# A gated state-space and SwiGLU block on 8 cores: 17 convolution tiles computed by VectorE, and padded copies written by ScalarE

## The diff under test

Of the 55 items of chunks 11 to 21, 17 are convolved by VectorE: group 2 of all eleven chunks and group 4 of the six odd ones. Each is one multiplication by a tap's weight into an f32 tile and six multiply-adds, each waiting for the one before; TensorE does no convolution for them. The padded copies of all 55 items are written by ScalarE, for the 17 into two tiles of their own. ScalarE applies SiLU to an item of TensorE one item later, and to one of VectorE four items later, out of SBUF. The waits on buffers follow. The eighth adaLN column piece waits for VectorE's use of the piece before.

```diff
--- before.py
+++ after.py
@@ -199,6 +199,8 @@
         dg = [M.alloc([7, 128], BF16) for _ in range(3)]
         padl = [M.alloc([8, 70], BF16) for _ in range(2)]
         padc = M.alloc([CT + 6], BF16)
+        padv = [M.alloc([8, 70], BF16) for _ in range(2)]
+        accv = [M.alloc([8, 64], F32) for _ in range(2)]
         junkx = Arena(arena, off_xbcBC, base=off_zcm).alloc([D], BF16)
 
         ME = Arena(arena, off_xbcc, base=off_xbcBC)
@@ -307,7 +309,9 @@
         diag = signal("dve_diag")
         proj = signal("pe_proj")
         conv = signal("pe_conv")
-        pad_v = signal("dve_pad")
+        padded = signal("act_pad")
+        padz = signal("dve_pads")
+        tap = signal("dve_tap")
         pevac_v = signal("dve_proj_out")
         pevac_a = signal("act_proj_out")
 
@@ -401,6 +405,9 @@
         items += [(c, g) for c in chunks[5:] for g in range(5)]
         z_cols = {2: slice(0, 512), 3: slice(512, 768)}
         conv_items = [n for n, (c, g) in enumerate(items) if 8 <= c < 22]
+
+        by_dve = [n for n in conv_items if n >= 15 and (items[n][1] == 2 or (items[n][1] == 4 and items[n][0] % 2 == 1))]
+        by_pe = [n for n in conv_items if n not in by_dve]
 
         late = {n: c - 14 for n, (c, g) in enumerate(items) if c >= 14 and c < 22 and g == 4}
         dft_at = items.index((2, 0)) + 3
@@ -654,7 +661,8 @@
             sp_rows(sp)
             sp.wait_ge(*modv.at(11))
             sp.wait_ge(*pevac_a.at(22, 4))
-            sp.wait_ge(*pevac_v.at(21, 4))
+            sp.wait_ge(*tap.at(by_dve[-1], 6))
+            sp.wait_ge(*padded.at(21, 4))
             sp_over(sp, "proj")
             sp_decay_const(sp)
             sp.wait_ge(*xtok_a.at(16))
@@ -704,6 +712,8 @@
                 for k in range(8):
                     ins = pe.matmul(PB(4 + q % 2), lhsT=scB[:, k, :], rhs=wa2[q % 2][:, k, :], start=(k == 0), stop=(k == 7))
             else:
+                if t == 8:
+                    pe.wait_ge(*modv.at(7))
                 ins = pe_ada_cols(pe, wa2[q % 2], PB(6), 8 * (t - 6))
             ins.then_inc(*ada.inc(t))
 
@@ -755,16 +765,18 @@
         def proj_out(n):
 
             c, gidx = items[n]
+            if 8 <= c < 22 and n >= 15:
+                return padded.at(c, gidx)
             return pevac_v.at(c, gidx) if c < 2 or 8 <= c < 22 else pevac_a.at(c, gidx)
 
         def pe_conv_mm(pe, n):
             c, gidx = items[n]
-            if not 8 <= c < 22:
+            if n not in by_pe:
                 return
             cc, pbb = c - 8, 2 + n % 2
             pe.wait_ge(*diag.at(cc))
-            pe.wait_ge(*pevac_v.at(c, gidx))
-            before = [m for m in conv_items if m < n and m % 2 == n % 2]
+            pe.wait_ge(*(padded if n >= 15 else pevac_v).at(c, gidx))
+            before = [m for m in by_pe if m < n and m % 2 == n % 2]
             if before:
                 pe.wait_ge(*pevac_a.at(*items[before[-1]]))
             elif n == 0:
@@ -1136,6 +1148,25 @@
                 act.activation(out=dst, in_=hx_ps(gidx, j, 0), func=AF.Identity, bias=smcol[:, j, ix:ix + 1],
                                scale=acol[:, j, ix:ix + 1]).then_inc(*hx_a.inc(gidx, j))
 
+        def act_pad(act, n):
+
+            c, gidx = items[n]
+            pa = n % 2
+            act.wait_ge(*proj.at(c, gidx))
+            if n in by_dve:
+                k = by_dve.index(n)
+                act.wait_ge(*(tap.at(by_dve[k - 2], 6) if k >= 2 else padz.at()))
+                dst = padv[k % 2]
+            else:
+                before = [m for m in by_pe if m < n and (items[m][1] == 0) == (gidx == 0) and (gidx == 0 or m % 2 == pa)]
+                act.wait_ge(*conv.at(*items[before[-1]]))
+                dst = padl[pa]
+            if gidx == 0:
+                ins = act.activation(out=padc[:, 3:3 + CT], in_=PB(pa)[:, 0:CT], func=AF.Identity)
+            else:
+                ins = act.activation(out=dst[:, :, 3:67], in_=PB(pa).rearrange("p (r w) -> p r w", r=8), func=AF.Identity)
+            ins.then_inc(*padded.inc(c, gidx))
+
         def act_item(act, n):
             c, gidx = items[n]
             pa = n % 2
@@ -1146,12 +1177,17 @@
                 act.activation(out=z_tok[:, gidx, z_cols[c]], in_=PB(pa)[:, 0:width], func=AF.Silu).then_inc(*pevac_a.inc(c, gidx))
             elif 8 <= c < 22:
                 cc = c - 8
-                act.wait_ge(*conv.at(c, gidx))
+                if n in by_dve:
+                    act.wait_ge(*tap.at(n, 6))
+                    conved = flat(accv[by_dve.index(n) % 2])
+                else:
+                    act.wait_ge(*conv.at(c, gidx))
+                    conved = PB(2 + pa)
                 if gidx == 0:
-                    dst, src = xbcc[:, cc, :], PB(2 + pa)[:, 0:CT]
+                    dst, src = xbcc[:, cc, :], conved[:, 0:CT]
                 else:
                     dst = xbcX[:, cc, tok0:tok0 + 512] if cc < 6 else xbcBC[:, cc - 6, tok0:tok0 + 512]
-                    src = PB(2 + pa)
+                    src = conved
                 act.activation(out=dst, in_=src, func=AF.Silu, bias=convb_col[:, cc:cc + 1]).then_inc(*pevac_a.inc(c, gidx))
             elif c == 22:
                 d0, ntok = (0, CT) if gidx == 0 else (CT + tok0, 512)
@@ -1167,7 +1203,19 @@
             act_hx(act, 0)
             act_hx(act, 1)
             for n in range(len(items)):
-                act_item(act, n)
+                if n >= 15 and n in conv_items:
+                    act_pad(act, n)
+                    if n - 1 in by_pe and n - 1 >= 15:
+                        act_item(act, n - 1)
+                    if n - 4 in by_dve:
+                        act_item(act, n - 4)
+                elif n > conv_items[-1]:
+                    for m in (n - 1, n - 4):
+                        if m in (by_pe if m == n - 1 else by_dve):
+                            act_item(act, m)
+                    act_item(act, n)
+                else:
+                    act_item(act, n)
                 if n in (2, 5):
                     t0, nt = groups[n // 3 + 3]
                     for i in range(t0, t0 + nt):
@@ -1388,7 +1436,8 @@
 
         def dve_diag(dve, c):
             if pos[c] >= 3 and 8 <= chunks[pos[c] - 3]:
-                dve.wait_ge(*conv.at(chunks[pos[c] - 3], 4))
+                before = chunks[pos[c] - 3]
+                dve.wait_ge(*conv.at(*[items[m] for m in by_pe if items[m][0] == before][-1]))
             for k in range(7):
                 ins = dve.tensor_scalar(out=dg[pos[c] % 3][:, k, :], in0=ident, scalar1=convw_col[:, c - 8, k:k + 1], scalar2=None, op0=ALU.mult)
             ins.then_inc(*diag.inc(c - 8))
@@ -1408,8 +1457,26 @@
             dve_hx(dve, 0)
             dve_hx(dve, 1)
 
+        def dve_conv(dve, n):
+
+            c, gidx = items[n]
+            k = by_dve.index(n)
+            dve.wait_ge(*padded.at(c, gidx))
+            if k >= 2:
+                dve.wait_ge(*pevac_a.at(*items[by_dve[k - 2]]))
+            acc, pad = accv[k % 2], padv[k % 2]
+            w = convw_col[:, c - 8, :]
+            dve.tensor_scalar(out=acc, in0=pad[:, :, 0:64], scalar1=w[:, 0:1], scalar2=None, op0=ALU.mult).then_inc(*tap.inc(n, 0))
+            for j in range(1, 7):
+                dve.wait_ge(*tap.at(n, j - 1))
+                dve.scalar_tensor_tensor(out=acc, in0=pad[:, :, j:j + 64], scalar=w[:, j:j + 1], in1=acc, op0=ALU.mult,
+                                         op1=ALU.add).then_inc(*tap.inc(n, j))
+
         def dve_proj(dve):
             dve.wait_ge(*pads.at())
+            for t in padv:
+                ins = dve.memset(t, 0.0)
+            ins.then_inc(*padz.inc())
             last = {}
             for n, (c, gidx) in enumerate(items):
                 pa = n % 2
@@ -1420,7 +1487,9 @@
                     dve.tensor_copy(out=uT[:, c, (gidx - 1) * 512:gidx * 512], in_=PB(pa)).then_inc(*pevac_v.inc(c, gidx))
                     if (c, gidx) == (1, 4):
                         dve_dft(dve)
-                elif 8 <= c < 22:
+                elif n in by_dve:
+                    dve_conv(dve, n)
+                elif 8 <= c < 22 and n < 15:
                     dve.wait_ge(*proj.at(c, gidx))
                     pad = "ctx" if gidx == 0 else pa
                     if pad in last:
```

## The program it belongs to

```python
def conv_rows(u, w, bias, rows, row_len):          # D_CONV = 7, row_len = 64 (context: one row of 256)
    b, L, ch = u.shape
    half = D_CONV // 2
    up = jnp.pad(u.reshape(b, rows, row_len, ch), ((0, 0), (0, 0), (half, half), (0, 0)))
    out = bias
    for k in range(D_CONV):
        out = out + up[:, :, k:k + row_len, :] * w[:, k]
    return out.reshape(b, L, ch)

def mixer_inputs(h, w_in, conv_w, conv_b, rows, row_len, full):
    p = h @ (w_in if full else w_in[:, XBC_OFF:])
    ...
    xbc = jax.nn.silu(conv_rows(rest[..., :CONV_DIM], conv_w, conv_b, rows, row_len))
    ...
```

## Where the time went without the edit

| what | value |
|---|---|
| time, median of 3 runs (lowest to highest) | 1258.38 us (1254.79 to 1308.04) |
| the profiled execution's own time | 1256.92 us |
| span in the profile, slowest of 8 cores | 1255.3 us (cores 1248.6 to 1255.3) |
| TensorE matmul busy | 1083.6 us, 86% of the span |
| VectorE busy | 452.4 us, 36% |
| ScalarE busy | 385.7 us, 31% |
| GpSimd busy | 281.3 us, 22% |
| convolution matmuls of 512 columns (L776) | 392, 95.4 us busy |
| projection matmuls (L752) | 642, 142.2 us busy |
| padded copies of 512 columns (L1432, VectorE) | 56, 38.5 us, 693 ns each |
| bias and SiLU (L1155, ScalarE) | 70, 45.0 us |

### Its profile

One profiled execution on the slowest core, in us unless ns is written; L12 is line 12 of the kernel. 1 busy time (PEld: TensorE's weight loads), 2 busy tenths in 40 slices (PEclk: granted clock), 3 DMA queues, 4 the chain that ended last, 5 costly groups with the idle time before them and its releaser, 6 DMA issues.

```text
span 1255.3 us, 18063 instructions; the slowest of 8 cores (1248.6 to 1255.3 us)
## 1 busy us (share of the span) xinstructions
PE 1083.6 (86%) x5890; PEld 543.4 (43%) x5972; DVE 452.4 (36%) x792; ACT 385.7 (31%) x756; POOL 281.3 (22%) x346
## 2 busy tenths in 40 slices
PE   1379999998997449999996775999999899999997
PEld 1234555444546334455543332444444344444443
DVE  3242312232222676566563664111110134112034
ACT  3252222211224444555544665211110121111021
POOL 5020000011100665565642000111202141123111
PEclk8599999999997555555556897999999999999999
DMA  9938273165621100000305231575555479688412
GB/s 214 151 103 143 34 135 42 10 79 81 88 25 47 26 1 1 2 1 1 64 6 115 87 92 31 74 90 68 67 71 78 62 127 171 84 115 117 65 37 117
DMA packets 101584, 91.71 MB, mean 73 GB/s; under 512 B 20632, under 2 KB 90904, under 8 KB 101368
## 3 DMA queue, kind: packets, MB, share of 16 engines
q0 software_dynamic: 90240, 55.63, 34.7%
q1 hardware_dynamic: 11256, 34.93, 8.7%
HBM read 137.39 MB, written 8.78 MB: 116 GB/s over the span
## 4 chain that ended last, share of the span: by engine, by line
PE 70%; DMA 8%; ACT 6%; DVE 6%; issue 5%; another core or an unknown queue 3%; POOL 1%; DVEq 0%; ACTq 0%; POOLq 0%; SPq 0%
PE ps L1053 12%; PE ps L1060 11%; PE ps L752 9%; PE ps L1085 6%; PE ps L776 6%; DMA arena<-w_ada 4%; PE ps L925 3%; PE ps L738 3%; PE ps L1101 3%; PE ps L1019 3%; DMA arena<-w_in 3%; PE ps L924 3%; PE ps L950 2%; DVE arena L1511 1%
## 5 line engine op out<-in xcount | busy, mean ns | idle before, releaser
L1053 PE MATMUL ps<-arena 128*128 128x512 bf16 x690 | 166.6, 382 | 5.0 <-SPq L649 3.3
L1060 PE MATMUL ps<-arena 128*128 128x512 bf16 x690 | 165.2, 380 | 1.7 <-DMA arena<-w_up 1.0
L752 PE MATMUL ps<-arena 128*128 128x512 bf16 (+3 forms) x642 | 142.2, 365 | 9.9 <-DMA arena<-w_in 5.4
L1652 DVE TENSOR_TENSOR arena<-arena,ps 128x512 bf16<-128x512 bf16 x88 | 60.5, 688 | 234.5 <-PE ps L1060 234.5
L1318 ACT ACTIVATE arena<-ps 128x512 bf16<-128x512 f32 x88 | 52.5, 597 | 245.0 <-PE ps L1053 245.0
L1085 PE MATMUL ps<-arena 128*128 128x512 bf16 x517 | 117.1, 383 | 4.7 <-DVE arena L1663 3.1
L1053 PEld LDWEIGHTS ps<-arena 128*128 128x128 bf16 x704 | 69.1, 98 | 88.6 <-issue 6.7
L1060 PEld LDWEIGHTS ps<-arena 128*128 128x128 bf16 x704 | 69.0, 98 | 84.8 <-issue 2.5
L776 PE MATMUL ps<-arena 128*128 128x512 bf16 x392 | 95.4, 382 | 6.0 <-DVE arena L1432 6.0
L752 PEld LDWEIGHTS ps<-arena 128*128 128x128 bf16 (+1 forms) x664 | 64.6, 99 | 76.4 <-issue 14.2
L1155 ACT ACTIVATE arena<-ps,arena 128x512 bf16<-128x512 f32 (+1 forms) x70 | 45.0, 645 | 170.6 <-PE ps L776 132.8
(11 more groups left out here) (178 smaller groups left out, 1422.5 us busy)
## 6 DMA issues: line engine op xcount, KB each, us to landing
arena<-x SPq DMA_DIRECT2D x32, 512.0 KB, 3.9
arena<-w_ada POOLq DMA_DIRECT2D x12, 1024.0 KB, 11.7
arena<-w_gate POOLq DMA_DIRECT2D x22, 512.0 KB, 7.4
arena<-w_up POOLq DMA_DIRECT2D x22, 512.0 KB, 9.6
arena<-w_down POOLq DMA_DIRECT2D x44, 256.0 KB, 4.4
out<-arena SPq DMA_DIRECT2D x16, 512.0 KB, 2.7
arena<-w_in POOLq DMA_DIRECT2D x16, 256.0 KB, 10.1
arena<-dftc SPq DMA_DIRECT2D x8, 256.0 KB, 5.9
```

Source lines behind the costliest of these rows:

```text
L752: ins = pe.matmul(PB(pa)[0:wc, 0:ntok], lhsT=w[:, k, 0:wc], rhs=rhs, start=(k == 0), stop=(k == 7))
L1053: ins = pe.matmul(PB(gb), lhsT=wgs[n % 2][:, k, fi * 128:(fi + 1) * 128], rhs=h2T[:, k, tok0:tok0 + 512], start=(k == 0), stop=(k == 7))
L1060: ins = pe.matmul(PB(ub), lhsT=wus[n % 2][:, k, fi * 128:(fi + 1) * 128], rhs=h2T[:, k, tok0:tok0 + 512], start=(k == 0), stop=(k == 7))
L1652: dve.tensor_tensor(out=hT[:, fc, tg * 512:(tg + 1) * 512], in0=sg[tg], in1=PB(1 if tg == 0 else 3), op=ALU.mult).then_inc(*hid.inc(hh, fc ...
```

## Measured

New time over old: 0.9846, so faster.

The changed kernel takes 1240.45 us (median of 5 runs, 1237.36 the lowest) where the kernel before takes 1258.19 us in the same comparison. Two of its five runs, and one of the five of the kernel before, fell into a slower state of the chip, and the ratio leaves these out: 0.9846, 95% interval [0.9825, 0.9868], about 19.4 us less (16.6 to 22.0), within 2%. The profiled execution spans 1235.8 us on its slowest core (cores 1225.8 to 1235.8), against 1255.3 us.

The account below looks back on a forecast made before the run. TensorE was taken to bound chunks 11 to 21, busy 24.28 of 25 us. Seventeen tiles gave 26 us, less 6 us returned as waiting for w_in: 20 us, from 1258 to 1238 us, 8 times in 10 between 1230 and 1251.

Parts of the forecast that it names:

- What TensorE loses: Chunks 11 to 21: seventeen fewer convolution tiles on TensorE, 1.53 us each, make 26 us.
- That a part turns into waiting: Chunks 15 to 20: removing six group 2 tiles mostly becomes waiting for w_in, 9 us less 3 us slack; 6 us back.
- the tiles outside the landings: Group 4 tiles lie behind the first use of the w_in columns and are kept as gain.
- The total: Whole kernel: 26 - 6 = 20 us gained, from 1258 us to 1238 us.
- VectorE and ScalarE keep up: Chunks 11 to 21: VectorE needs 6.4 us a tile, 19 us per two chunks; ScalarE stays under half busy.
- the late start of a dependent step: VectorE's multiply-adds: each dependent step starts about 0.17 us late, beside 0.75 us for the multiply-add.
- The last tile: VectorE's tile of chunk 21 is covered by the projections of chunk 22, narrowly.
- The other side: VectorE's padded-row taps cost twice 0.75 us, a tile 12 us, ending near 1305 us; slower by over 2%: 0.06.

## Afterwards

### Why the prediction was right, and where its sum was not

The main cause: the 17 convolution tiles that VectorE took over free 26.0 us of TensorE, 1.53 us each, and about a third of what the change is worth is taken back because the next chunk's `w_in` columns are asked for too late, which costs a longer wait and, behind it, matmuls at half clock. With the `w_in` loads asked for a chunk earlier the changed kernel takes 1227.06 us and the kernel before 1255.27 us, 28.2 us apart; with the loads as the change left them, the ratio 0.9846 makes it 19.4 us.

- **What TensorE loses: right.** The forecast took 17 x 1.53 = 26 us. With the loads out of the way the change is worth 28.2 us, and of the 2.2 us beyond the 26, 1.8 were waits of TensorE for padded copies that stood behind VectorE's adaLN work. The forecast had not counted these. By themselves they gave nothing that could be seen: with the 55 copies on ScalarE and all convolutions on TensorE the ratio was 1.0000 [0.9983, 1.0018].
- **That a part turns into waiting: right, and the size of that term too.** The forecast took 6 us back, for the six group 2 tiles that lie between the issue of `w_in` and its first use. The wait on the slowest core grew from 5.4 to 12.0 us, by 6.6, and by 5.4 us on the average of the eight cores. With just these six tiles put back on TensorE, 9.2 us of matmuls, the time rose by some 2 us (ratio 0.9863 against 0.9846, intervals overlapping). Net of all else, the eleven tiles that VectorE kept in that kernel gave (1 - 0.9863) x 1258 = 17.2 us, about their slots of 11 x 1.53 = 16.8 us: the tiles outside the landings were gain, as forecast.
- **What was left out: the clock behind the wait.** The slowest core's granted clock falls to 0.91 and 0.88 in two stretches of 25 us, after waits of 3.1 and 4.7 us. Its chain then shows the projections of 256 columns at 1.17 and 1.86 us, against 1.03 us behind the other waits; an adaLN piece at 3.29 instead of 1.74 us; a convolution at 2.99 instead of 1.53 us. Together that is 0.14 + 0.83 + 1.55 + 1.46 = 4.0 us. The Trainium skill (TensorE: Matmul & The Clock Gate, "HAM oscillation — how this bites in real kernels") says that matmuls which follow a wait for a DMA can start at half rate; this trace agrees, with 2.99 against 1.53 us.
- **The sum on the slowest core.** From the first projection of chunk 11 to the first matmul of the dt stage, the trace has 380.04 - 191.09 = 188.95 us before and 362.07 - 190.21 = 171.86 us after: 17.1 us. The terms give 26.0 - 6.6 - 4.0 + 1.8 = 17.2 us. The same stretch of the changed kernel with earlier loads takes 346.03 - 191.19 = 154.84 us; of the 17.0 us that it saves, 12.0 are the wait and 4.0 the half clock. The last 1.0 us lies in how a wait is read: it is counted from the end of the last matmul, and a convolution's group ends 1.69 us after its start where its slot is 1.53 us, so that each of the six waits is 0.16 us longer than its row says. (The kernel before also has six waits, three for `w_in` and three for a copy, so this drops out of the 17.1 us.) Of the 17.0 us some 13 show in the time, since the slowest cores of the two profiled executions also differ ahead of this stretch and behind it.
- **The total: right, in part by luck.** The forecast was 20 us and the ratio says 19.4 (16.6 to 22.0), which cannot be told from 20. In the stretch of these chunks the slowest core gave 17.1 us, because the forecast left out -4.0 us for the clock and +1.8 us for the copies. The spans of the two slowest cores differ by 19.5 us all the same: these are two different cores, core 0 before and core 7 after, and the second is also 2.4 us quicker ahead of the stretch and behind it, where the change moves no work. On the average of the eight cores the stretch went from 186.8 to 166.6 us, by 20.2.
- **VectorE and ScalarE keep up: right, with room.** A tile was forecast at 6.4 us and takes 5.6: the tap was read rightly (751 ns against 750), the late start of a dependent step is 0.10 us and not 0.17. TensorE never waited for a tap, not even with the loads early, where VectorE is busy for 17 of 25 us; ScalarE stayed under half busy (at most 11.8 of 25 us in these chunks). The last tile was called narrowly covered; VectorE is done with it and its adaLN work at 358.5 us, and ScalarE's last piece of chunk 22 ends at 361.7 us, so 3 us are left.
- **The other side did not come.** The strongest way to a slower kernel was a tap from the padded rows at twice 0.75 us. It takes 0.751 us with the padded bf16 rows as one operand and the f32 sum as the other. (The sum of that case, 5.5 x 9 us on 1258, makes 1307 and not 1305.)

What stays open is why the first two landings behind a `w_ada` piece take longer than the later ones, in every kernel with the old order (11.8 and 13.3 us against 9.7 to 10.1 us in the changed one), and differ by core. Behind the second of them SyncE starts another load, 512 KB of `b_ada` at 262.54 us, which takes 7.1% of the 16 DMA engines from 256 to 276 us; behind the first there is none. Nothing here separates the loads of one core, or of the cores, from each other. Why one wait is followed by the lower clock and another is not stays open too.

### What to carry to other kernels

When work leaves a full engine, ask of each piece between which two events it stood: a tile between the issue of a load and the first use of its data hides that load, and once it is gone the time mostly comes back as a wait. Look for the landings in the chain of waits before pricing such a piece at its slot, and move the issue ahead in the same change: that order of two loads was worth 3 us before this change and 13 us after it. Price the wait on the core that waits longest, since in these runs that core was the slowest, and allow for some matmuls behind it at half clock.

### What the runs showed of the hardware

A wait of 3.8 us for `w_in` in the kernel before left the granted clock at 1.00 on its slowest core, from 240 to 300 us:

```profile
287.76 1.03 PE L752 MATMUL ps<-arena 128*128 128x256 bf16 x8 [3.79 <-DMA arena<-w_in]
```

Waits of 3.1 and 4.7 us after the change were each followed by some 3.5 to 5 us of matmuls at about half rate (the 1.2 of the two levels 1.2 and 2.4 GHz). The length of a wait alone does not tell whether the clock falls.

In the trace after, a load of 256 KB of `w_in` landed 6.0 us after its issue when the last 1024 KB of `w_ada` had been issued 10.9 us ahead of it, and 9.7 to 13.3 us after it when they had been issued 0.9 us ahead. The wait for the same bytes also differed between cores of one run by more than a factor of two (4.9 to 12.0 us in sum). In all four profiled executions with the old order of loads the slowest core was the one that waited most: 5.4 us before, 12.0 us after the change, 7.7 us with six tiles put back, 6.6 us with the copies alone.
